# A first mixer whose pooling, output rows and modulation loads are rearranged

**Profile.** One profiled execution on the slowest core, in us unless ns is written; L12 is line 12 of the kernel. 1 busy time (PEld: TensorE's weight loads), 2 busy tenths in 40 slices (PEclk: granted clock), 3 DMA queues, 4 the chain that ended last, 5 costly groups with the idle time before them and its releaser, 6 DMA issues.

```text
span 2075.3 us, 37687 instructions
## 1 busy us (share of the span) xinstructions
PE 2012.0 (97%) x14115; PEld 1863.6 (90%) x14115; DVE 1515.0 (73%) x2591; ACT 1008.9 (49%) x1331; POOL 12.0 (1%) x15
## 2 busy tenths in 40 slices
PE   7899999999999999999999999999999999999997
PEld 6887899999999888888799999999999998888886
DVE  5757568996887666666679766688878866666665
ACT  3641344455555444444446554444555554444443
POOL 0100000000000000000000000000000000000000
PEclk9999899999999999999999999999999999999998
DMA  6526657776556677777644545677765567777773
GB/s 271 184 107 263 224 168 242 232 230 222 186 178 218 222 241 242 245 240 242 228 154 155 190 155 182 204 232 231 230 204 178 187 217 237 242 241 243 240 244 134
DMA packets 134443, 440.03 MB, mean 212 GB/s; under 512 B 14912, under 2 KB 15168, under 8 KB 130496
## 3 DMA queue, kind: packets, MB, share of 16 engines
q1 hardware_dynamic: 116480, 406.06, 60.2%
q10 hardware_dynamic: 17856, 32.51, 4.2%
HBM read 402.86 MB, written 35.65 MB: 211 GB/s over the span
## 4 chain that ended last, share of the span: by engine, by line
PE 91%; DVE 4%; DMA 2%; ACT 2%; issue 1%; SPq 0%; DVEq 0%; ACTq 0%
PE ps L544 28%; PE ps L546 27%; PE ps L545 27%; PE ps L778 3%; PE ps L695 1%; DMA arena<-in_w_ada 1%; DVE ring_lo L368 1%; PE ps L754 1%; ACT ring_hi L362 1%; PE ps L537 1%; PE ps L689 0%; PE ps L530 0%; DMA ring<-in_down 0%; DVE arena L1224 0%; PE ps L712 0%
## 5 line engine op out<-in xcount | busy, mean ns | idle before, releaser
L368 DVE TENSOR_TENSOR ring_lo<-ring,ring_hi 128x1024 fp32r<-128x1024 f32 x632 | 775.1, 1228 | 309.6 <-ACT ring_hi L362 306.4
L362 ACT ACTIVATE ring_hi<-ring 128x1024 fp32r<-128x1024 f32 x632 | 668.0, 1057 | 647.8 <-PE ps L546 565.8
L544 PE MATMUL ps<-h_hi,ring_lo 128*128 128x256 f32 x2816 | 808.1, 287 | 23.4 <-DVE ring_lo L368 11.2
L546 PE MATMUL ps<-h_hi,ring_hi 128*128 128x256 f32 x2816 | 793.8, 282 | 0.0
L545 PE MATMUL ps<-h_lo,ring_hi 128*128 128x256 f32 x2816 | 793.7, 282 | 0.0
L544 PEld LDWEIGHTS ps<-h_hi,ring_lo 128*128 128x128 f32 x2816 | 534.5, 190 | 29.1 <-issue 21.5
L545 PEld LDWEIGHTS ps<-h_lo,ring_hi 128*128 128x128 f32 x2816 | 535.7, 190 | 0.4 <-issue 0.2
L546 PEld LDWEIGHTS ps<-h_hi,ring_hi 128*128 128x128 f32 x2816 | 534.6, 190 | 0.0
L545 PE MATMUL ps<-ring_lo,w_hi 128*128 128x512 f32 x1024 | 398.3, 389 | 0.0
L546 PE MATMUL ps<-ring_hi,w_hi 128*128 128x512 f32 x1024 | 398.3, 389 | 0.0
L544 PE MATMUL ps<-ring_hi,w_lo 128*128 128x512 f32 x1024 | 398.3, 389 | 0.0
(11 more groups left out here) (264 smaller groups left out, 1304.2 us busy)
## 6 DMA issues: line engine op xcount, KB each, us to landing
ring<-in_down SPq DMA_DIRECT2D x256, 512.0 KB, 4.3
ring<-in_up SPq DMA_DIRECT2D x256, 512.0 KB, 3.7
ring<-in_w_in SPq DMA_DIRECT2D x80, 512.0 KB, 3.5
kept_z<-wf ACTq DMA_DIRECT2D x124, 256.0 KB, 3.0
xT<-kept_z SPq DMA_DIRECT2D x124, 256.0 KB, 4.2
arena<-in_w_ada SPq DMA_DIRECT2D x24, 1024.0 KB, 7.7
ring<-in_wq SPq DMA_DIRECT2D x32, 512.0 KB, 3.8
ring<-in_w_out_ssd SPq DMA_DIRECT2D x8, 512.0 KB, 4.4
```

Source lines behind the costliest of these rows:

```text
L362: nc.scalar.activation(ring_hi[:, part_slot(m), :], ring[:, slot(m), :], ACT.Copy).then_inc(S("high"), 1)
L368: ns.tensor_tensor(ring_lo[:, part_slot(n), :], ring[:, slot(n), :], ring_hi[:, part_slot(n), :].bitcast(fp32), ALU.subtract)\
L544: mm(psum, s_lo, m_hi, start=start, stop=False)
L546: return mm(psum, s_hi, m_hi, start=False, stop=stop)
```

**Old kernel.**

| what | before |
|---|---|
| time, median of 3 (lowest to highest) | 2073.39 us (2072.6 to 2074.78) |
| the profiled execution's own time | 2077.13 us |
| span of the profile | 2075.3 us |
| TensorE busy, share of the span | 2012.0 us, 97% |
| VectorE busy | 1515.0 us, 73% |
| ScalarE busy | 1008.9 us, 49% |
| GpSimd busy | 12.0 us, 1% |
| TensorE's share of the chain that ended last | 91% |
| mean granted clock of TensorE | 0.984 |

**Reference program.**

```python
def pool_mixer(u, pool_w, pool_b, pool_scale):        # windows 2, 4, 8, 16, one per group of 128 channels
    ...
        win_sum = cs_pad[:, w:] - cs_pad[:, :S]
        count = jnp.minimum(t + 1, w).astype(jnp.float32)[None, :, None]
        pooled.append(win_sum / count)
    pooled = jnp.stack(pooled, axis=2)
    mixed = pooled - ug
    y = jnp.einsum("bsgc,gcd->bsgd", mixed, pool_w.astype(jnp.float32)) + pool_b.astype(jnp.float32)
    y = y * pool_scale.astype(jnp.float32)

def first_block(...):
        mod = (c_act @ w_ada[l] + b_ada[l]).reshape(Bsz, N_MOD, D_MODEL)
        shift_m, scale_m, gate_m, shift_f, scale_f, gate_f = [mod[:, i] for i in range(N_MOD)]
        h = modulate(rmsnorm(x, norm_mix[l]), shift_m, scale_m)
        proj = h @ w_in[l]
        y_pool = pool_mixer(proj[..., :s_z], ...)
        y_ssd = ssd_mixer(...)     # 16 heads; ends: y = y * silu(z); return rmsnorm(y, ssd_norm)
        y = jnp.concatenate([y_pool, y_ssd], axis=-1) @ w_out[l]
        x = x + gate_m[:, None, :] * y
        h = modulate(rmsnorm(x, norm_ffn[l]), shift_f, scale_f)
        y = peer(h, w_query[l], ...)
```

**Modification.**

- Pooling: TensorE multiplies the pool channels by `pool_w` first, with tokens on the partitions, and then by a banded matrix (window mean minus the token) that the host makes; the GpSimd part and `inv` are gone. `pool_w` leaves the ring.
- `w_out`: the pooled products go between the heads into banks of their own (`pool_rows`) and are added to the residual first. The products of the heads run on unnormed rows, scaled by `ssd_norm` on ScalarE, and the reciprocal root is applied at evacuation. Square sums go chunk by chunk between other products.
- Modulation: the loads of sections 1 and 0 change places in each turn; section 2 is summed on VectorE ahead of the heads; the loads of sections 3, 4 and 5 are moved; the closing products have 64 columns where they had 1.
- The first two blocks of `w_in` and of the query projection are multiplied in turns, chunk by chunk (`split_pair`).

```diff
-        W_OUT = [("pool", 0), ("pool", 1), ("pool", 2), *[("ssd", m) for m in range(6)], ("pool", 3),
-                 ("ssd", 6), ("ssd", 7)]
-        W_OUT_BANK = (0, 1, 2, 3, 4, 5, 0, 1)
+        W_OUT = [*[("pool", i) for i in range(KC // 2)], *[("ssd", m) for m in range(KC)]]
+        POOL_BANK = (4, 5, 0, 1)
+        SSD_BANK = (2, 3, 4, 5, 0, 1, 2, 3)
...
             for k in range(4):
-                ada_load(0, k)
+                ada_direct_load(k)
                 if k == 3:
                     load(0, *blocks[0][1:3])
-                ada_direct_load(k)
+                ada_load(0, k)
...
+                    if label == "w_out" and b == 2:
+                        sp.wait_ge(S("ada_acc"), 2)
+                        for k in range(4):
+                            ada_load(3, k)
...
+                    if first["wq0"] < n <= first["wq0"] + 4:
+                        if n == first["wq0"] + 1:
+                            sp.wait_ge(S("w_out_evac"), KC)
                             sp.wait_ge(S("ada_acc"), 3)
+                        ada_load(5, n - first["wq0"] - 1)
...
+            def split_pair(n, banks, chunk_sem, chunk_base=0):
+                for k in range(2):
+                    wait_parts(pe, n + k)
+                for c in range(KC):
+                    pe.wait_ge(S(chunk_sem), chunk_base + c + 1)
+                    for k in range(2):
+                        last = product(PS[banks[k]][:, 0:T], parts(n + k, c * P, (c + 1) * P),
+                                       (h_hi[:, c, :], h_lo[:, c, :]), c == 0, c == KC - 1)
...
-            for i in range(XBC_TILES, XBC_TILES + 8):
+            for i in range(XBC_TILES, XBC_TILES + 7):
                 in_product(i)
+            pe.wait_ge(S("pool_in"), 32)
+            for tt in range(TT):
+                for g in range(NPOOL):
+                    last = mm(PS[3 + tt][:, g * P:(g + 1) * P], u[:, g, tt * P:(tt + 1) * P],
+                              pool_w[:, g * P:(g + 1) * P], start=True, stop=True)
+            last.then_inc(S("pooled_ps"), 1)
+            in_product(XBC_TILES + 7)
...
+            def pool_rows(m):
+                i = m // 2
...
+                for c in range(NPOOL):
+                    last = mm(PS[POOL_BANK[i]][:, m % 2 * T:(m % 2 + 1) * T],
+                              ring[:, slot(n), (m % 2 * NPOOL + c) * P:][:, 0:P], mixT[:, c, :],
+                              start=(c == 0), stop=(c == NPOOL - 1))
...
+                if h == 1:
+                    ada(2)
                 if h == 3:
...
                     for g in range(NPOOL):
-                        last = mm(PS[4 + g // 2][:, (g % 2) * T:(g % 2 + 1) * T],
-                                  ring[:, slot(n), g * P:(g + 1) * P], p_mix[:, g, :], start=True, stop=True)
+                        dst = PS[4 + g // 2][:, (g % 2) * T:(g % 2 + 1) * T]
+                        mm(dst, pooled[:, 0, g * P:(g + 1) * P], band_a[:, g, :], start=True, stop=False)
+                        last = mm(dst[:, P:], pooled[:, 1, g * P:(g + 1) * P], band_b[:, g, :], start=False, stop=True)
+                if h >= 9:
+                    pool_rows(h - 9)
+                if h == HEADS - 2:
+                    pool_rows(6)
+            pool_rows(7)
+            for c in range(KC):
+                pe.wait_ge(S("chunk_sq"), c + 1)
+                last = mm(PS[6][:, 0:T], ones, sq[:, c, :], start=(c == 0), stop=(c == KC - 1))
...
+                last = mm(PS[SSD_BANK[0]][:, 0:T], ring[:, slot(w_out_block("ssd", 0)), c * P:(c + 1) * P], zs[:, c, :],
+                          start=(c == 0), stop=(c == KC - 1))
...
+            for m in range(1, KC):
...
+                linear(w_out_block("ssd", m), PS[SSD_BANK[m]][:, 0:T], zs)
+                if m >= 2:
+                    x_square_sum(m - 2)
+                if m == 4:
+                    ada(3)
...
             for i in range(18, 24):
                 low_in(i)
+                ada_chunk(2, i - 18)
...
+            for c in range(6, KC):
+                ada_chunk(2, c)
...
-            for c in range(HC):
-                ada_chunk(2, c)
-            norm_dve("ssd", mixT[:, NPOOL:, :], mixT[:, NPOOL:, :], lambda c: col("ssd_norm", c))
-            for c in range(HC, KC):
-                ada_chunk(2, c)
-            ada_out(2)
             for m in range(KC):
-                for c in (2 * m % KC, 2 * m % KC + 1):
-                    ada_chunk(3 + m // 4, c)
+                dve.wait_ge(S("block_used"), w_out_block("pool", m // 2) + 1)
+                STT(xT[:, m, :], PS[POOL_BANK[m // 2]][:, m % 2 * T:(m % 2 + 1) * T],
+                    mod[:, 2 * KC + m:2 * KC + m + 1], xT[:, m, :], ALU.mult, ALU.add).then_inc(S("pool_evac"), 1)
...
+            for m in range(KC):
...
                 dve.wait_ge(S("block_used"), w_out_block("ssd", m) + 1)
-                STT(xT[:, m, :], PS[W_OUT_BANK[m]][:, 0:T], mod[:, 2 * KC + m:2 * KC + m + 1], xT[:, m, :],
-                    ALU.mult, ALU.add).then_inc(S("w_out_evac"), 1)
+                part = hT[:, 6 + m % 2, :]
+                link(STT(part, PS[SSD_BANK[m]][:, 0:T], mod[:, 2 * KC + m:2 * KC + m + 1], rstd, ALU.mult, ALU.mult))
+                TTn(xT[:, m, :], part, xT[:, m, :], ALU.add).then_inc(S("w_out_evac"), 1)
+                for c in (2 * m + 2, 2 * m + 3):
+                    if c < 2 * KC:
+                        ada_chunk(3 + c // KC, c % KC)
...
-            for k in range(NPOOL):
-                src, dst = u_pad if k == 0 else p_sum[1 - k % 2], p_sum[k % 2]
-                link(g_.tensor_tensor(dst[:, k:, UPAD:], src[:, k:, UPAD:],
-                                      src[:, k:, UPAD - 2 ** k:UPAD - 2 ** k + T], ALU.add))
-                link(g_.tensor_tensor(p_mix[:, k, :], dst[:, k, UPAD:], inv[:, k, :], ALU.mult))
```

More of the change, by code:

```diff
@@ L145, in decoder_kernel @@
         ada_direct = region(8192, KC, D)
[L146 removed]
+        ADA_AT = {0: (0, 4096), 2: (12288, 24640), 3: (12288, 24640), 4: (0, 8192), 5: (20544, 12288)}
+        ADA_BANK = {0: 7, 2: 5, 3: 7, 4: 7, 5: 7}
+        ADA_COLS = 64
         def ada_chunks(s, c, n=1):
@@ L173, in decoder_kernel @@
         cexp = region(9296, 2, P)
-        p_sum = (region(10576, NPOOL, UPAD + T), region(6656, NPOOL, UPAD + T))
-        p_mix = region(9552, NPOOL, T)
+        pool_w = region(6656, NPOOL * P)
+        pooled = region(9552, TT, NPOOL * P)
+        band_a = region(10576, NPOOL, T)
+        band_b = region(11600, NPOOL, P)
         qT = region(0, LISTS, T)
@@ L478, in _ @@
                         sp.wait_ge(S("ada_acc"), 1)
-                        ada_load(2, 2 + (i - 9) // 2)
+                        ada_load(2, (i - 9) // 2)
+                    if i == 13:
+                        sp.dma_start(pool_w, A["pool_w"]).then_inc(S("pool_in"), 16)
+                        sp.dma_start(region(10576, NPOOL * (T + P)), A["band"]).then_inc(S("pool_in"), 16)
+                    if i in (15, 17):
+                        if i == 15:
+                            sp.wait_ge(S("conv_ready"), 1)
+                            sp.wait_ge(S("block_used"), first["w_dt"] + 1)
+                        ada_load(2, 2 + (i - 15) // 2)
                     if n == first["w_in2"] + 6:
@@ L491, in _ @@
                         sp.dma_start(A["x_spill"], xT[:, :, :]).then_inc(S(f"x_out{l}"), 16)
[L492 to L497, removed]
-                    b = n - first["w_out"]
-                    if label == "w_out" and 3 <= b < 5:
-                        if b == 3:
+                    b = n - first["w_out"]
+                    if label == "w_out" and b == 2:
+                        sp.wait_ge(S("ada_acc"), 2)
+                        for k in range(4):
+                            ada_load(3, k)
+                    if label == "w_out" and b in (6, 7):
+                        if b == 6:
                             sp.wait_ge(S("y_gated"), KC)
                             sp.wait_ge(S("pool_out"), 1)
[L503 to L510, removed]
+                        ada_load(4, 2 * b - 12)
+                        ada_load(4, 2 * b - 11)
+                    if first["wq0"] < n <= first["wq0"] + 4:
+                        if n == first["wq0"] + 1:
+                            sp.wait_ge(S("w_out_evac"), KC)
                             sp.wait_ge(S("ada_acc"), 3)
-                        ada_load(5, b - 8)
-                    if n in (first["wq0"] + 1, first["wq0"] + 3):
-                        ada_load(5, (n - first["wq0"]) // 2)
+                        ada_load(5, n - first["wq0"] - 1)
                     n += 1
@@ L535, in ada @@
                 pe.wait_ge(S("ada_acc"), i + 1)
+                if i >= 2:
+                    pe.wait_ge(S("mod_ready"), i + 1)
                 for j in range(KC):
-                    last = mm(PS[7][:, s * KC + j:s * KC + j + 1], ada_acc[:, i % 2, j * P:(j + 1) * P],
-                              ones[:, 0:1], start=True, stop=True)
```

(164 more changed lines are left out.)

50 lines of the change are left out of this document (14 added, 36 removed).

**Outcome.** Change in run time: -0.55%.

| what | before | after |
|---|---|---|
| median of the runs taken together (lowest to highest) | 2073.39 us (2069.36 to 2074.86) | 2061.15 us (2060.37 to 2063.36) |
| span of the profile | 2075.3 us | 2059.4 us |
| TensorE busy | 2012.0 us | 2002.8 us |
| mean granted clock of TensorE | 0.984 | 0.990 |

The ratio of after to before is 0.9945, with a 95% interval of 0.9931 to 0.9960. The kernel is faster by about 11 to 12 us where 19 us were forecast.

A forecast was written before the change was run, and what follows sets the result against it. TensorE was taken to set the end of the first mixer, at times waiting for VectorE or at a lowered clock. Gains of 4 + 4 + 3 + 8 + 2, about 21 us, less 2 us for new waits, gave 2054 us, range 2045 to 2063.

The forecast's parts named there:

- The start: Start of the first mixer: loading the directly multiplied part first saves about 2 us, taking blocks 0 and 1 in turns about 2 more.
- Pooling: Before the heads: without GpSimd the VectorE chain regains 5 us, the clock 2; replacement work costs about 3; net 4 us.
- Pool rows among the heads: In w_out: pooled products moved among the heads, where TensorE is nearly full, gain only its waits there, about 3 us.
- The norm's wait and the clock behind it: In w_out: rows on unnormed heads, with square sums between them, regain about 8 us of normalising wait and lowered clock.
- The paired query blocks: In the query projection: multiplying the first two blocks in turns saves 2 us.
- The way to a loss: Heads and w_out: VectorE becomes the bound, the last w_ada load starves query blocks; 2080 us; chance of slower 0.03.

**Why the prediction was right in direction and too large in size.**

The kernel is faster, 2061.15 against 2073.39 us, mainly because TensorE no longer stands still in front of the output products and no longer runs them at a lowered clock. In the kernel before it stood still there for 4.0 us: 0.8 us for the normed rows and 3.2 us for VectorE's chunk sums of modulation section 2, which the change moves ahead of the heads. Behind that the products that close sections 2 to 4, five output blocks and the last square sums took 33.0 us, 7.1 us more than at full clock (3.46 us for 16 instructions of a block); in a second trace of the same kernel 31.2 us, 5.2 us more. In the changed kernel TensorE waited for nothing there, and the clock was 1.00 over the 30 us of the output blocks. From the first head to the first query product it took 88.4 us, against 97.2 and 95.4 us.

Making TensorE wait again in the changed kernel, for the reciprocal root with four more of VectorE's chunk sums ahead of it, gave 6 us of the 11 us back (ratio to before 0.9974 instead of 0.9945), and 8.6 us of that stage by the trace. The wait for the root alone, without those sums, cost 4.4 us there: 2.4 us of waiting, and 2 us because the first output block behind it ran partly at 1.2 GHz and took 5.41 us instead of 3.46. No run put the sums of section 2 back where they stood; their 3.2 us are read from the trace.

The forecast was 2054 us, a gain of 19 us; its range, 2045 to 2063 us, holds the measured time. Step by step:

- **The start, 4 us expected** from loading first the part of the modulation that TensorE multiplies directly, and from taking the first two blocks in turns. The first traces of the two kernels showed 4.1 us at the dt product (77.14 to 73.00 us). But the four kernels with the old start reached it at 75.3 to 77.1 us and the four with the new one at 73.0 to 73.7 us, 2.6 us between the means; the first trace of before was the latest of them. Put back alone, the old start cost 2.3 us in the trace and nothing that the times resolve. The mechanism was right, the size read from one execution too large.
- **Pooling, 4 us net expected:** 7 us from no longer slowing VectorE's chain and the clock behind it, less 3 us for the products and sums that replace GpSimd's work. That GpSimd held VectorE up was right, and so was the size: with GpSimd's pooling left out of the old kernel, the stage from the dt product to the heads took 48.4 us instead of 54.6 to 55.8, and the kernel about 7 us less. What was mis-sized was the price of doing it otherwise: 4.7 us (the changed kernel took 53.1 us in that stage). Beside the old kernel without pooling, TensorE had 1.9 us more of products, waited 2.0 us instead of 0.7 for a VectorE step behind the moved sums, 0.9 us for ScalarE's copies and 3.5 us instead of 1.8 for block parts, less 1.4 us of a wait for an evacuation that is gone. With the transfers of section 2 and of the band the DMA engines were busy for 0.84 of a 17 us window there, against 0.50 without pooling, and a block landed only at 95.14 us, 6.18 us behind what released it; that these loads made it late was not tried by itself. Net gain: 1.5 to 2.7 us by the trace of the changed kernel; of the four other kernels with its pooling three took 53.2 to 54.1 us in that stage and one 56.8 us, more than before the change.
- **Pool rows among the heads, 3 us expected from TensorE's waits there: the step that missed most.** It gained next to nothing. There was too little to fill: of the 28.2 us that the heads took in the old kernel, TensorE was busy for 26.9, so it waited 1.3 us, which fell to 0.3. And one group of rows is multiplied twice; with the second one left out the stage fell by 1.7 us. In sum, from the first head row to the last pool row the changed kernel took 44.8 us; the old heads, all eight pool rows at full clock (13.8 us) and the 2.6 us of products that came into the loop make 44.6 us.
- **The norm's wait and the clock behind it, 8 us expected.** The size held: with the step before it, the stage took 7.0 to 8.9 us less. The wait was misread. TensorE's idle 4 us in the old kernel were put down to the norm, but 3.2 of them were for the chunk sums of section 2; a block of pooled rows, multiplied meanwhile, had covered most of the norm's wait. That the size came out is therefore in part luck: by the trace much of it rests on moving these sums, which the prediction counts only as a cost. Taking the norm out of the way was still needed, as the pooled rows no longer cover it: put back, that wait cost 4.4 us. That square sums go between the other products was part of this step, and no run took it by itself.
- **The paired query blocks, 2 us expected** from multiplying the first two blocks of the query projection in turns. From the first query product to the keys the changed kernel took 49.3 us, against 51.1 and 52.1. But that product waits 5.3 us, where it waited 4.2, because the pair needs the low parts of two blocks. About 1 us is left (0.7 to 1.6), and no run took the pair by itself.

The way to a loss that the prediction named, VectorE as the bound and starved query blocks, did not come. In the output blocks VectorE was busy for 27.2 of 30 us, but TensorE for all of them, and behind the first query product TensorE waited only 0.5 us more for VectorE ahead of the keys, as before.

Up to the keys, the products behind the query projection, the change gained 14 to 18 us by the traces, where 21 were summed. The times show 11 to 12. Part of this gap is the choice of execution: both traced executions of the old kernel took 2077.1 us, 1.3 to 3.7 us above its medians, while that of the changed kernel was its median. The rest of the program, the same in all kernels, took from 1791.3 to 1799.6 us in the eight traces; nothing ties this spread to the change.

**What to carry to other kernels.**

A wait of the matrix engine costs more than its length when the clock falls behind it: here 2.4 us came to 4.4. Move a normalisation behind the product if its factor can be applied to the result, and look at what each wait ends on before naming it: here most of the idle time beside a norm was for other sums. Before an engine is freed, cost what takes over its work, transfers and ordering included: here 4.7 of 6 to 7 us went back. Where two traces are compared, take a second trace of the same kernel first; here the same kernel reached the keys 3.3 us earlier in its second trace, and the part that nobody touched took from 1791.3 to 1799.6 us.

**What the runs showed of the hardware that was not expected.**

Behind a wait of only 2.4 us the clock was lowered (0.69 granted over the next 5.5 us). In two traces of one unchanged kernel the same waits, 0.8 and 3.2 us, put the lowered stretches in different places: the product right behind them took 2.61 us in one and 3.58 in the other, the next five blocks 20.06 and 18.88 us. Small VectorE steps of 16x256 elements lasted until the 128-partition GpSimd instruction that they met was done, 0.85 to 1.57 us instead of 0.41, and ended 0.26 to 0.27 us behind it; the reciprocal, with a single input, took 1.74 us with and without GpSimd.
